# Stick-breaking attention: a scan that reads its input twice, a second output accumulator, and an output copy moved within its step

### What is the reference?

```python
def stick_breaking(q, k, v, b_sb, q_pos, k_pos):
    scale = q.shape[-1] ** -0.5
    z = jnp.einsum('bthe,bshe->bhts', q, k) * scale + b_sb.astype(jnp.float32)[None, :, None, None]
    mask = k_pos[None, :] < q_pos[:, None]
    log_stay = jnp.where(mask, jax.nn.log_sigmoid(-z), 0.0)
    later = lax.cumsum(log_stay, axis=3, reverse=True) - log_stay
    a = jnp.where(mask, jnp.exp(jax.nn.log_sigmoid(z) + later), 0.0)
    return jnp.einsum('bhts,bshe->bthe', a, v)
```

### What was edited?

Three edits in `stick_prompt_phase`. The PSUM tensor `BY` and its memset are gone, and the scan's second operand is R itself, the same access as the first. `YP` becomes two PSUM tensors used in turn by chunk, and the opening matmul of chunk n waits for the copy of chunk n-2. ScalarE's output copy stands at the end of its iteration instead of at its head.

```diff
-        YP = m.ps("YP", [P, CH])
-        BY = m.ps("BY", [P, CH])
+        YP = [m.ps(f"YP{i}", [P, CH]) for i in range(2)]
...
-                act.activation(YS[n % 2][:, :], YP[:, :], ACT.Copy).then_inc(y_ok, 1)
+                act.activation(YS[n % 2][:, :], YP[n % 2][:, :], ACT.Copy).then_inc(y_ok, 1)
...
             for s in range(N + TURN + 2):
-                if s - TURN - 2 in closing:
-                    output(closing.index(s - TURN - 2))
                 for h in range(2):
                     if s + 1 < N:
                         gates(s + 1, h)
                 for h in range(2):
                     if 0 <= s - TURN < N and by_act(s - TURN, h):
                         evict(s - TURN, h)
+                if s - TURN - 2 in closing:
+                    output(closing.index(s - TURN - 2))
...
-            dve.memset(BY[:, 0:1], 0.0)
...
-                dve.tensor_tensor_scan(PR[x % 2][:, i, h, 0:n][:, ::-1], r, BY[:, 0:1].broadcast_to([P, n]), before, ALU.mult, ALU.bypass).then_inc(p_ok, 1)
+                dve.tensor_tensor_scan(PR[x % 2][:, i, h, 0:n][:, ::-1], r, r, before, ALU.mult, ALU.bypass).then_inc(p_ok, 1)
...
-                if v in opening and n:
-                    pe.wait_ge(y_ok, n)
+                if v in opening and n >= 2:
+                    pe.wait_ge(y_ok, n - 1)
...
-                    ins = pe.matmul(YP[d, a:CH], V[g % 2][:, QT_ * k + v % QT_, d], T[(2 * v + h) % NT_][:, a:CH],
+                    ins = pe.matmul(YP[n % 2][d, a:CH], V[g % 2][:, QT_ * k + v % QT_, d], T[(2 * v + h) % NT_][:, a:CH],
```

### What does the profiler show before the change?

How to read it: one execution, slowest core, us unless ns; L and a number is a source line. 1 busy time by engine, 2 the same in 40 slices (tenths; PEclk the granted TensorE clock), 3 DMA queues, 4 the chain that set the end, 5 groups by cost and what they waited for, 6 DMA issues and landing times. The chain is left out here.

```text
span 3842.6 us, 57281 instructions
## 1 busy us (share of the span) xinstructions
PE 3535.0 (92%) x21045; PEld 3027.2 (79%) x21045; DVE 1739.2 (45%) x3262; ACT 1308.1 (34%) x2469; POOL 1063.7 (28%) x1316
## 2 busy tenths in 40 slices
PE   8999999799958895688997997999999999999997
PEld 8999999444435564555665877999999999999997
DVE  2211100589946555744665443434434434433533
ACT  3321111688823433333443222232232232232222
POOL 0101000467613334423442004403502502501300
PEclk9999999899958786598998998999999999999999
DMA  6564443210054316486995554465465455555533
GB/s 207 204 206 153 159 146 124 86 42 9 9 124 94 73 39 189 130 244 221 355 354 178 165 164 139 147 209 165 136 212 169 150 182 183 159 170 181 156 107 110
DMA packets 507484, 600.34 MB, mean 156 GB/s; under 512 B 98485, under 2 KB 407350, under 8 KB 502230
## 3 DMA queue, kind: packets, MB, share of 16 engines
q1 hardware_dynamic: 478576, 477.71, 40.7%
q0 software_dynamic: 20992, 66.08, 5.2%
q10 hardware_dynamic: 7656, 53.04, 4.2%
HBM read 502.93 MB, written 143.91 MB: 168 GB/s over the span
## 5 line engine op out<-in xcount | busy, mean ns | idle before, releaser
L3268 PE MATMUL p_PS<-p_HI,p_WUH 128*128 128x424 f32 (+1 forms) x1280 | 457.3, 357 | 15.8 <-DVE p_WUL L3204 15.8
L3270 PE MATMUL p_PS<-p_HI,p_WUL 128*128 128x424 f32 (+1 forms) x1280 | 454.5, 355 | 0.0
L3269 PE MATMUL p_PS<-p_LO,p_WUH 128*128 128x424 f32 (+1 forms) x1280 | 453.1, 354 | 0.0
L3269 PE MATMUL p_PS<-p_UL,p_WDH 128*128 128x424 f32 (+1 forms) x1280 | 453.0, 354 | 0.0
L3268 PE MATMUL p_PS<-p_UH,p_WDH 128*128 128x424 f32 (+1 forms) x1280 | 452.7, 354 | 0.0
L3270 PE MATMUL p_PS<-p_UH,p_WDL 128*128 128x424 f32 (+1 forms) x1280 | 452.4, 353 | 0.0
L3214 DVE TENSOR_TENSOR p_WDL<-p_WD,p_WDH 128x512 fp32r<-128x512 f32 x320 | 221.6, 695 | 454.6 <-ACT p_WDH L3147 454.6
L3092 POOL CAST p_WUH<-p_WU 128x1024 fp32r<-128x1024 f32 x160 | 168.6, 1054 | 931.3 <-PE p_PS L3270 532.9
L408 PE MATMUL p_PP<-p_WH,p_HH 128*128 128x384 f32 (+1 forms) x1224 | 416.3, 340 | 9.1 <-DVE p_HL L342 4.6
L409 PE MATMUL p_PP<-p_WL,p_HH 128*128 128x384 f32 (+1 forms) x1224 | 406.8, 332 | 0.0
L410 PE MATMUL p_PP<-p_WH,p_HL 128*128 128x384 f32 (+1 forms) x1224 | 406.6, 332 | 0.0
(11 more groups left out here) (429 smaller groups left out, 6721.4 us busy)
## 6 DMA issues: line engine op xcount, KB each, us to landing
p_WU<-in_w_up SPq DMA_DIRECT2D x160, 512.0 KB, 4.1
p_WD<-in_w_down SPq DMA_DIRECT2D x320, 256.0 KB, 2.7
cw_K<-in_cache_sb_k SPq DMA_DIRECT2D x192, 192.0 KB, 4.1
cw_V<-in_cache_sb_v POOLq DMA_DIRECT2D x192, 192.0 KB, 5.1
out_s_wk<-in_cache_win_k ACTq DMA_DIRECT2D x64, 382.5 KB, 3.9
out_s_wv<-in_cache_win_v ACTq DMA_DIRECT2D x64, 382.5 KB, 4.3
p_HH<-scratch_xh SPq DMA_DIRECT2D x34, 512.0 KB, 4.7
p_HL<-scratch_xl SPq DMA_DIRECT2D x34, 512.0 KB, 5.4
```

The costliest lines, as they stand in the source:

```text
L3268: pe.matmul(out, hi, rhi, start=first, stop=False)
L3269: pe.matmul(out, hi, rlo, start=False, stop=False)
L3270: return pe.matmul(out, lo, rhi, start=False, stop=last)
```

### What were the times without the change?

| what | value |
|---|---|
| time, median of 3 runs | 3850.7 us (3844.18 to 3855.42) |
| the profiled execution | 3844.18 us, span 3842.6 us |
| TensorE (PE) busy | 3535.0 us, 92% of the span |
| VectorE (DVE) busy | 1739.2 us, 45% |
| ScalarE (ACT) busy | 1308.1 us, 34% |
| GpSimd (POOL) busy | 1063.7 us, 28% |

### What happened to the run time?

Change in run time: +2.3%.

The changed kernel takes 3939.0 us (median of 4, 3930.3 to 3942.2) against 3847.4 us for the kernel before in the same runs: ratio 1.0231, 95% interval 1.0206 to 1.0256. It is slower by 2.3%. The forecast was 3961 us, +110 us; measured were +92 us by the two medians, +89 us by the ratio.

What follows compares the result with a forecast made beforehand. VectorE was taken to bound the prompt phase, with GpSimd behind it with slack. Turn-taking lengthens it from 346 to 456 us (438.6 + 5 + 12), other parts nothing: 3850.7 + 110 = 3961 us, range 3925 to 4050.

Steps and rivals of the forecast that it cites:

- (1a): Scan in the stick-breaking prompt phase: reading its second operand from SBUF does not change its own duration; 0 us.
- (1b): Same phase: VectorE's scans and GpSimd's products, which overlapped, take turns once scans have two SBUF inputs; +110 us.
- rival B: Prompt phase: turn-taking with nothing given back and copies not beside products; +247 us, 4098 us; chance 0.14.
- The alternating sum: Prompt phase under strict alternation: scans plus products, 508.2 us, less 480 handovers at 0.145 us, gives 438.6 us.
- The 12 us for waits on transposes: Added to the phase: a third of VectorE's 32.7 us of transpose waits, when neither engine may be at work.
- The 5 us for steps with two copies: Added to the phase: in one step in four, two copies (1.36 us) outlast a product (1.20 us).
- the lower end (+92): Low end of the turn-taking loss in the phase: strict alternation, 438.6 us against 346 us.
- Rival C: Prompt phase: TensorE's clock falls, to half at worst, and becomes the bound; +130 to +180 us, 4005 us; chance 0.10.
- (2): YP doubled: TensorE's wait at the opening matmul goes back by one chunk; worth nothing.
- (3): ScalarE's output copy moved behind gates and evictions: gain at most 6.0 us, taken as nothing.
- Rival A: Prompt phase: no turn-taking, scans and products keep their durations; about 3849 us, no change; chance 0.13.
- Rival D: Faster: no turn-taking, and ScalarE's 10.9 us of waits for the output copy reach the end whole; 3840 us; chance 0.03.

Runs made afterwards that it cites:

- the two memset runs: GpSimd's product replaced by a constant memset of W, in the kernel before (3847.4 us, ratio 1.0007) and in the changed kernel (3845.0 us, ratio 0.9998).
- half-scan timelines: Kernel before with the scan's second operand in SBUF for one head only: head 1 3865.8 us, ratio 1.0041; head 0 3888.4 us, ratio 1.0104.

### Why was the prediction right, and where its size was off?

**What bounds the phase** (VectorE, GpSimd behind it with slack): right. With a fill in place of the product, GpSimd's busy time falls from 245 to 111 us and the phase stays at 345 us against 346; GpSimd had not set the pace.

**(1a) The scan alone, taken at nothing**: right, 4 ns on 1.27 us (the two memset runs). The access costs that the Trainium skill gives (Perfetto Trace Analysis, Optimizing Scalar/DVE Operations) would have made it shorter, by an estimated 65 ns; the trace does not agree (1268 ns with the second operand in PSUM, 1272 with it in SBUF).

**(1b) Turn-taking**: right in mechanism and place, carried over from two pairs of instructions in another phase. Shown by three kinds of run: it comes with the second input's being in SBUF, goes when GpSimd stops reading, and one input read by GpSimd is enough. The signs came too: wide scans at a mean of 1.861 us (1.8 to 2.4 forecast), products at a median of 2.007 (1.7 to 2.4). This is as the Trainium skill has it (SBUF — State Buffer, Who interferes with whom): two SBUF inputs on VectorE against a reading GpSimd instruction, not against one that only writes. That a scan with its second operand in PSUM does not feel a product was read from scan pairs that all had products beside them for a part; the fill in the kernel before confirms it (1268 ns without products, 1264 with them). The 115 ns that the prediction names beside rival B stand in the same page of the Trainium skill for a DMA whose descriptors GpSimd writes; between two computing instructions the handover gave time back here, 0.15 us.

**The size.** The alternating sum of 438.6 us was close: the phase took 434.5 us. What missed are the two terms on top. The 12 us for waits on transposes (a third of 32.7 is 11, not 12) came to nothing: VectorE's waits for them fell from 32.7 to 8.7 us; as I read it, VectorE now comes to its copies later, and the transposes are done. The 5 us for steps with two copies doesn't show in the phase either, though no run isolates it. With both terms at nothing, and handovers of 0.15 us, the sum is 508.2 - 72 = 436 us, +90 us, and the time 3850.7 + 90 = 3941 us. So the error of 22 us is 17 us of terms that should not have been there, 3 us from the handovers (whose 0.15 us is read from the result, so this part is a fit), and 2 us left; the lower end (+92) was drawn 3 us too high. VectorE's own rows give the same loss without any handover: its scans are longer by 144 x 0.597 + 96 x 0.316 = 116 us, its waits for transposes and R shorter by 25 us and its copies by 2, which makes 90 us where the phase shows 89. The part that the prediction lacked is in this account: blocked time comes in part out of waits that were there before.

**The clock and the other engines**: a fall below 1.00 that costs nothing was right: 0.95 to 0.98 in the windows, with TensorE busy 80 to 84% and VectorE 99 to 100%. Rival C did not happen. TensorE's busy time was forecast lower, at 339 of 456 us; it is 357 of 435 us, because the phase is shorter and the records a little longer (transposes 288 ns on average, 280 before). The products hold the buffers of G longer, as forecast, and ScalarE waits 57.8 us for them; with VectorE busy throughout, neither it nor TensorE took over.

**(2) and (3), at nothing**: right in sum; shown by the changed kernel against the one with the scan's edit alone (3939.0 and 3939.3 us). ScalarE's wait ahead of the output copy fell from 10.9 to 4.0 us, not to nothing. Where nothing blocks, the two edits shorten the phase by 4.6 us. That lies under the bound of 6.0 us, but by luck: the bound was VectorE's wait for R, which is 6.5 us in both memset runs, and what shrank was its wait for transposes (32.0 to 27.7 us), which the prediction did not connect with the output copy. That without the second YP the cover is gone, as the prediction says, is shown by the 12 us in the phase with the copy at the end.

**Rival B** (nothing given back, copies unhidden, +247 us) fell: copies lie beside products and each handover gives time back. **Rival A** fell by the profile itself: scans and products both grew. **Rival D** needed A.

### What carries over to other kernels?

Before giving a VectorE instruction a second SBUF operand, look at what GpSimd reads at the same time: if both engines are well used, add the two busy times, less what the handovers give back, instead of taking the larger. An operand that has no influence on the result still counts by where it lies; a single element in PSUM kept two engines apart here and was worth 2.3% of the kernel. Look through the whole trace for a pair of the same kinds of instruction that start together: their durations give the price of a meeting before anything is built; a term for waits on top of such a sum needs a reason, as blocked time can come out of waits that are there already.

### What did the runs show of the hardware?

- A second input of one broadcast SBUF element blocks as much as one of 513 different elements (1.861 and 1.862 us a scan), though the operation bypasses it.
- The engines alternate when both have work queued; a handover to a queued instruction gives back about 0.15 us against the sum of both alone; in the half-scan timelines one to an instruction that must first be signalled takes about 0.08 us.
- Blocked time stands inside the records: VectorE looked 99 to 100% busy and GpSimd 92 to 96%, with work for 77% and 57% of the phase (334 and 249 of 435 us, by the durations before). Busy shares rose as the kernel got slower.
- The same number of two-input scans cost 1.0% when they were the first of their step and 0.4% when they were the second.
